# Moving the modulation chunks of one MLP into the attention loops of the second network, and loading three in chunks ahead of them

## The chip, the cores and the metric

The kernel runs on one core of a Trainium2 chip. The metric is the device time of one execution in microseconds (us). Before the change the median of three runs is 1888.85 us (1887.72 to 1895.49). One further execution was profiled; it took 1889.55 us, and the span from its first to its last instruction is 1887.6 us.

## What is computed

Two small transformer networks run one after the other on the same 256 tokens of width 1024, two layers each. Every layer is steered by a vector of six modulation parts (shift, scale and gate, for the mixer and for the MLP), which comes from the conditioning vectors alone and not from the tokens:

```python
def modulation(cvec, w_mod, b_mod):
    m = (jax.nn.silu(cvec) @ w_mod + b_mod)[..., None, :]
    return jnp.split(m, 6, axis=-1)

# first network, per layer (x: 256 tokens, cx: 256 context tokens, dropped after layer 0)
u = (rmsnorm(x, g_mix) * (1 + sc1) + sh1) @ w_in      # 1024 x 2080
x = x + ga1 * (mixers(u) @ w_out)                     # pooling, gated linear attention, attention
x = x + ga2 * squared_relu_mlp(rmsnorm(x, g_mlp) * (1 + sc2) + sh2, w_up, w_down)

# second network, per layer
mod = (c_act @ w_ada[l] + b_ada[l])[:, None, :]       # 1024 x 6144
h = rmsnorm_2(x, g_mix_pre[l]) * (1.0 + scale_a) + shift_a
y = hybrid_mixer(h, w_in[l], ...)                     # 1024 x 1956, three kinds of attention
x = x + gate_a * rmsnorm_2(y, g_mix_post[l])
h = rmsnorm_2(x, g_ffn_pre[l]) * (1.0 + scale_f) + shift_f
x = x + gate_f * rmsnorm_2(swiglu(h, w_gate_up[l], w_down[l]), g_ffn_post[l])
```

The modulation weights are 1024 x 6144 for each of the four layers. They are cut into 48 chunks of 1024 x 512, 2 MB each.

## The kernel before

**Weights and the ring.** All weights come from HBM through a ring of three slots of 2 MB in SBUF. SyncE issues the loads in one fixed order, `LOADS`, which the function `loads` writes down; `take(m)` puts the next `m` modulation chunks at a place in it. A load waits until the chunk three places before it has been read: for a modulation chunk that is a count on `m_filled`, for a layer's weight chunk a count on `slot_read`. TensorE signals `slot_read` with the first matmul without another signal after it has left the chunk (`through`, `mm`). A modulation chunk that follows a weight chunk also waits until that chunk has landed.

**Split weights.** A layer's weight chunk is used in two parts: ScalarE rounds it into the arena (`split`, L2157, into `upper`), VectorE subtracts and writes the remainder back into the slot (`split`, L1328, into `lower`). TensorE waits for both in `weights`, and each product takes three matmuls (`three`). A split of a whole chunk is one ScalarE and one VectorE instruction of 128 x 4096; in the trace they carry the lines of the helpers, L2081 and L1272. The chunk that TensorE waits for next is split by `after(...)` at a written place in the order of both engines. `split_part` does a half of a chunk.

**Modulation chunks.** They are used unsplit. `fill` (L637) takes the next chunk of `due`, waits for its slot and multiplies it into PSUM bank `MB`, with 8 matmuls in the program, which the trace shows as 16. All chunks of one of the five `BATCHES` add into the same bank at rows of their own. When a batch is complete, ScalarE copies the bank out (`sums`, to `part_sums`), TensorE brings it into columns (`mod_columns`) and VectorE stores them (`mod_columns`, `modulate`). `gate` makes the gates from `part_sums`.

**Where the fills are.** 4 at the start, 16 in the mixer of the first network's layer 0, 8 in its MLP (two in each quarter `q`, behind the up and behind the down chunks), 12 in the mixer of layer 1, and 4 in each layer of the second network (`layer2`): one ahead of everything, which waits for `x_ready` half way, one behind the third in chunk, one behind `scores(1)` and one ahead of the fourth in chunk.

**A layer of the second network.** In TensorE's order: the first fill; `normed` turns the tokens; `project` for in chunks 0 and 1; a prefix sum of the forget logs, which waits for `lf_ready`; the latents turned; `project(2, t)`; the second fill; the fox heads turned, which waits for `qa_ready`; the products with `w_uq` and `w_ukv` from `params` (loaded as `par2b`); scores 0 and 1; the third fill; the moba heads turned; the fourth fill; `project(3, t)` around two more scores. Then comes the attention loop over `j` from `AHEAD` = 4 to 15. A step does `values(j - 4)`, `weights_turned(j - 2)` and `scores(j)`; VectorE adds the mask and takes the largest (`largest`), ScalarE takes the exponents (`exponents2`). In steps 4 and 5 the mla heads are turned as well. Steps 8 to 11 hold the two halves of the split of out chunk 0 and the sums of squares, step 11 `sums`, step 12 `mod_columns`. After the loop comes the product with the out chunks.

On VectorE and ScalarE the split of in chunk 2 stands behind the statements on the latents and ahead of `lf_ready` (in `layer2`, `split(after(("in2", l, 1)))`). VectorE copies the first tile of `project(2, t)` out of its bank only behind the split of in chunk 3.

## Time and profile before

| | before |
|---|---|
| median of 3 runs | 1888.85 us |
| profiled execution, time | 1889.55 us |
| profiled execution, span | 1887.6 us |
| TensorE matmul busy | 1735.5 us, 92% |
| VectorE busy | 1073.4 us, 57% |
| ScalarE busy | 708.4 us, 38% |
| GpSimd busy | 84.1 us, 4% |
| mean granted TensorE clock | 0.948 |
| chain that ended last | PE 76%, DVE 12%, ACT 6%, DMA 3% |
| HBM read | 305.44 MB, 163 GB/s over the span |

PE is TensorE, DVE is VectorE, ACT is ScalarE, POOL is GpSimd and SP is SyncE, whose rows (SPq) are the starts of loads. A granted clock of 1.00 is 2.4 GHz and 0.50 is 1.2 GHz. Matmuls overlap in the pipeline, so the step from one start to the next is what one costs in a dense stretch, and less than its length.

### The profile page before, as it was taken

Reading aid. Unit: us, or ns where it says so; the run is one execution under the profiler, and the core shown is the slowest. Engines: PE = TensorE matmul, PEld = TensorE weight load, DVE = VectorE, ACT = ScalarE, POOL = GpSimd, SP = SyncE. Lnnn points to the kernel's source line nnn. Section 1 sums busy time; section 2 is a strip of 40 time slices with the busy share of each in tenths; the row PEclk is TensorE's granted clock in tenths of the full one; section 3 lists DMA queues with packets and bytes.
Section 4 is the critical chain, followed back from the end, with each engine's and each line's share of the span. In section 5 each row is a group of like instructions: output and inputs, shape, how many; then the busy total and the mean of one; then the engine's idle time right before and its main releaser. Section 6 shows DMA issues by size and latency. Waiting matters only on the chain.

```text
span 1887.6 us, 25837 instructions
## 1 busy us (share of the span) xinstructions
PE 1735.5 (92%) x10684; PEld 1401.8 (74%) x10684; DVE 1073.4 (57%) x1648; ACT 708.4 (38%) x892; POOL 84.1 (4%) x95
## 2 busy tenths in 40 slices
PE   4999988999999999988989997977999979779998
PEld 1886556777777777764679995665999766669996
DVE  2665556554444446754667676555666455566654
ACT  2323444421322123433544444363333334633332
POOL 0120000100000001100000001001000010010000
PEclk8999887999999999998999998988999989889999
DMA  9325970323344434358545555432555554235552
GB/s 346 112 94 213 339 246 2 112 89 135 136 156 147 140 134 146 111 196 320 201 156 178 192 194 176 155 134 80 178 187 174 182 206 153 93 112 179 179 175 93
DMA packets 172388, 309.20 MB, mean 164 GB/s; under 512 B 3280, under 2 KB 54736, under 8 KB 171632
## 3 DMA queue, kind: packets, MB, share of 16 engines
q1 hardware_dynamic: 168608, 293.98, 44.7%
q10 hardware_dynamic: 3376, 12.00, 1.7%
q8 instruction: 85, 1.39, 0.3%
q0 software_dynamic: 288, 1.57, 0.2%
q14 instruction: 31, 0.25, 0.0%
HBM read 305.44 MB, written 2.10 MB: 163 GB/s over the span
## 4 chain that ended last, share of the span: by engine, by line
PE 76%; DVE 12%; ACT 6%; DMA 3%; issue 2%; POOL 1%; DVEq 0%; ACTq 0%; POOLq 0%; SPq 0%
PE bank L584 57%; PE twin L584 16%; DVE ring_r L1272 3%; ACT arena_r L2081 3%; PE bank L593 3%; ACT arena L2081 3%; DMA ring<-in_w_mod 2%; DVE arena L1272 1%; DMA ring<-in_w_in 1%; POOL rs L2532 1%; DVE params L1272 1%; DVE arena_r L1272 0%; DVE X L1832 0%; DVE arena_r L1951 0%; ACT actT_r L2081 0%
## 5 line engine op out<-in xcount | busy, mean ns | idle before, releaser
L584 PE MATMUL bank<-arena_r 128*128 128x512 f32 (+2 forms) x2104 | 695.2, 377 | 15.4 <-DVE arena_r L1951 6.7
L1272 DVE TENSOR_TENSOR ring_r<-ring,arena_r 128x4096 fp32r<-128x4096 f32 (+4 forms) x99 | 394.4, 3984 | 206.6 <-ACT arena_r L2081 205.8
L584 PEld LDWEIGHTS bank<-arena_r 128*128 128x128 f32 x2104 | 401.4, 191 | 95.4 <-issue 8.3
L2081 ACT ACTIVATE arena_r<-ring 128x4096 fp32r<-128x4096 f32 (+4 forms) x99 | 324.1, 3274 | 382.0 <-PE bank L584 139.1
L584 PE MATMUL twin<-actT_r,arena_r 128*128 128x256 f32 x1440 | 265.0, 285 | 4.2 <-DVE arena L1354 2.4
L584 PE MATMUL bank<-ring_r,arena_r 128*128 128x512 f32 x624 | 246.4, 395 | 0.0
L584 PEld LDWEIGHTS twin<-actT_r,arena_r 128*128 128x128 f32 x1440 | 227.0, 193 | 5.6 <-issue 2.8
L584 PE MATMUL bank<-arena_r,actT_r 128*128 128x512 f32 (+3 forms) x616 | 216.4, 383 | 7.1 <-DVE ring_r L1272 3.2
L2081 ACT ACTIVATE arena<-bank 128x512 f32<-128x512 f32 (+6 forms) x190 | 90.3, 475 | 323.7 <-PE bank L584 271.6
L584 PE MATMUL twin<-actT_r,ring_r 128*128 128x256 f32 x736 | 209.1, 284 | 0.0
L584 PE MATMUL bank<-ring_r,actT_r 128*128 128x512 f32 (+3 forms) x488 | 181.0, 371 | 0.0
L584 PE MATMUL bank<-actT_r,arena_r 128*128 128x256 f32 (+1 forms) x496 | 168.4, 340 | 0.6 <-issue 0.4
L584 PE MATMUL bank<-actT_r,ring_r 128*128 128x256 f32 (+1 forms) x496 | 165.8, 334 | 0.0
L584 PEld LDWEIGHTS bank<-arena_r,actT_r 128*128 128x128 f32 x616 | 118.8, 193 | 35.4 <-issue 12.0
L584 PEld LDWEIGHTS twin<-actT_r,ring_r 128*128 128x128 f32 x736 | 142.3, 193 | 0.0
L584 PEld LDWEIGHTS bank<-ring_r,arena_r 128*128 128x128 f32 x624 | 119.5, 191 | 25.5 <-issue 1.0
L584 PE MATMUL bank<-ring,cpad 128*32 128x512 f32 x768 | 108.4, 691 | 30.0 <-DMA ring<-in_w_mod 22.3
L2532 POOL TENSOR_TENSOR rs<-ms,neghalf 128x1 f32<-128x1 f32 (+2 forms) x48 | 48.2, 1003 | 1730.7 <-DVE ms L1771 617.0
L1272 DVE TENSOR_TENSOR params<-bank,GA 128x512 f32<-128x512 f32 x76 | 52.5, 691 | 104.0 <-PE bank L584 102.7
L584 PEld LDWEIGHTS bank<-ring_r,actT_r 128*128 128x128 f32 x488 | 93.9, 192 | 14.8 <-issue 1.4
L584 PEld LDWEIGHTS bank<-actT_r,arena_r 128*128 128x128 f32 x496 | 94.1, 190 | 14.3 <-issue 4.5
L584 PEld LDWEIGHTS bank<-actT_r,ring_r 128*128 128x128 f32 x496 | 94.2, 190 | 9.4
(206 smaller groups left out, 1702.3 us busy)
## 6 DMA issues: line engine op xcount, KB each, us to landing
ring<-in_w_mod SPq DMA_DIRECT2D x24, 2048.0 KB, 9.2
ring<-in_w_ada SPq DMA_DIRECT2D x24, 2048.0 KB, 8.6
ring<-in_w_gate_up SPq DMA_DIRECT2D x44, 1024.0 KB, 7.7
ring<-in_w_down SPq DMA_DIRECT2D x20, 2048.0 KB, 7.8
ring<-in_w_up SPq DMA_DIRECT2D x16, 2048.0 KB, 7.8
ring<-in_w_in SPq DMA_DIRECT2D x12, 2048.0 KB, 8.5
ring<-in_w_out SPq DMA_DIRECT2D x8, 2048.0 KB, 8.6
ring<-in_w_down SPq DMA_DIRECT2D x8, 1792.0 KB, 7.5
```

The lines of the kernel that those rows point to most:

```text
L584: ins = nc.tensor.matmul(out_, lhsT, rhs, start=start, stop=stop)
L593: ins = nc.tensor.transpose(out_, in_, ident[0:n, 0:n])
L1272: return v.tensor_tensor(o, x, y, op)
L2081: return nc.scalar.activation(o, x, func, **kw)
L2532: nc.gpsimd.tensor_tensor(rs[:, at:at + n], ms[:, at:at + n], neghalf[:, at:at + n], ALU.pow)\
```

## The change

Eight fills leave the MLP of the first network's layer 0. In each layer of the second network the first two fills are taken out and six are put into the attention loop: two in step 4, one in each of steps 5 to 8. The batches are cut anew to fit. In the order of loads the modulation chunks leave the MLP, and in the second network in chunks 0, 1 and 2 stand in a row, then `par2b`, one modulation chunk, in chunk 3, seven modulation chunks and the out chunks. `fill` loses its argument. The copy out and the columns of the third batch move from steps 7 and 13 to steps 13 and 14 of layer 1's mixer. The split of the first out chunk in the second network moves from steps 8 and 9 to 10 and 11 on ScalarE, and from 9 and 10 to 11 and 12 on VectorE. The arithmetic, the number of fills (48) and the bytes are the same.

```diff
 NFIRST = 4
-BATCHES = [NFIRST, 16, 16, 8, 4]
+BATCHES = [NFIRST, 16, 12, 8, 8]
...
             for kind in ("up1", "down1"):
-                out += [(kind, l, 2 * q + i) for i in range(2)] + take(1 if l == 0 else 0)
+                out += [(kind, l, 2 * q + i) for i in range(2)]
     for l in range(L):
         ins = [("in2", l, c) for c in range(len(CH2))]
-        out += [("par2a", l, 0)] + ins[:1] + take(1) + ins[1:3] + [("par2b", l, 0)] + take(1) + ins[3:] + take(2)
+        out += [("par2a", l, 0)] + ins[:3] + [("par2b", l, 0)] + take(1) + ins[3:] + take(7)
...
-SUMS1, COLUMNS1, HALVES1 = [20, 7], [21, 13], [20, 12]
+SUMS1, COLUMNS1, HALVES1 = [20, 13], [21, 14], [20, 12]
...
                             if m % 2 == 1 and gates:
                                 gate(l, 5, *gates.pop(0))
-                    if l == 0:
-                        fill()
                     for half in range(2):
...
-                    if l == 0:
-                        fill()
                 through()
 
             def layer2(l):
-                fill(lambda: pe.wait_ge(x_ready, updates("par2", l)))
                 normed([0, 1], 2 * (L + l))
...
                 for t in range(TS):
                     project(2, t)
 
-                fill()
                 pe.wait_ge(qa_ready, nth(qa_ready))
...
+                    if AHEAD <= j < AHEAD + 5:
+                        fill()
+                    if j == AHEAD:
+                        fill()
                     if j == 12:
                         mod_columns(L + l + 1)
...
-                    if j in (9, 10):
-                        split_part(("out2", l, 0), j - 9)
+                    if j in (11, 12):
+                        split_part(("out2", l, 0), j - 11)
...
-                    if j in (8, 9):
-                        split_part(("out2", l, 0), j - 8)
+                    if j in (10, 11):
+                        split_part(("out2", l, 0), j - 10)
```

SyncE's order of loads, from the last down chunks of the first network's layer 1 to the first gate_up chunk of the second network. `in_w_ada` are modulation chunks, `in_w_in` in chunks, 128x388 is `par2a` and 128x2560 is `par2b`. Before:

```order
48 L548 DMA ring<-in_w_down 128x8x512 [waits slot_read] x2
49 L503 DMA params<-in_par 128x388 [waits slot_read]
50 L532 DMA ring<-in_w_in 128x8x420 [waits slot_read]
51 L527 DMA ring<-in_w_ada 128x8x512 [waits slot_read,slot_in2]
52 L532 DMA ring<-in_w_in 128x8x512 [waits slot_read] x2
53 L510 DMA params<-in_par 128x2560 [waits slot_in2,slot_read,x_ready]
54 L527 DMA ring<-in_w_ada 128x8x512 [waits m_filled,slot_in2]
55 L532 DMA ring<-in_w_in 128x8x512 [waits slot_read]
56 L527 DMA ring<-in_w_ada 128x8x512 [waits slot_read,slot_in1]
57 L527 DMA ring<-in_w_ada 128x8x512 [waits m_filled]
58 L536 DMA ring<-in_w_out 128x8x512 [waits slot_read]
```

And with the change:

```order
40 L548 DMA ring<-in_w_down 128x8x512 [waits slot_read] x2
41 L503 DMA params<-in_par 128x388 [waits slot_read]
42 L532 DMA ring<-in_w_in 128x8x420 [waits slot_read]
43 L532 DMA ring<-in_w_in 128x8x512 [waits slot_read] x2
44 L510 DMA params<-in_par 128x2560 [waits slot_in2,slot_read,x_ready]
45 L527 DMA ring<-in_w_ada 128x8x512 [waits slot_read,slot_in2]
46 L532 DMA ring<-in_w_in 128x8x512 [waits slot_read]
47 L527 DMA ring<-in_w_ada 128x8x512 [waits slot_read,slot_in1]
48 L527 DMA ring<-in_w_ada 128x8x512 [waits m_filled]
49 L527 DMA ring<-in_w_ada 128x8x512 [waits slot_read]
50 L527 DMA ring<-in_w_ada 128x8x512 [waits m_filled] x4
51 L536 DMA ring<-in_w_out 128x8x512 [waits m_filled] x2
```

In chunks 1 and 2 take the place of a modulation chunk and in chunk 1; behind in chunk 3 seven modulation chunks stand where two stood, and each of the last four, and both out chunks, wait for a fill (`m_filled`).

TensorE's order at the end of `project(3, 1)` and in steps 4 to 6 of the attention loop. `arena,zspare` and `arena,params` are the values, the rows of L593 the turned weights and heads, `twin` the scores, and `ring,cpad` a fill (8 matmuls each). Before:

```order
3908 L584 MATMUL bank<-arena_r,actT_r 128x512
3909 L584 MATMUL bank<-arena,zspare 128x65 x4
3910 L593 MATMUL bank<-cons,arena 128x128 x4
3911 L584 MATMUL twin<-params 128x256 x2
3912 L593 MATMUL bank<-cons,arena 96x128 x16
3913 L584 MATMUL bank<-arena,params 128x65 x4
3914 L593 MATMUL bank<-cons,arena 128x128 x4
3915 L584 MATMUL twin<-params 128x256 x2
3916 L593 MATMUL bank<-cons,arena 96x128 x16
3917 L584 MATMUL bank<-arena,zspare 128x65 x4
3918 L593 MATMUL bank<-cons,arena 128x128 x4
3919 L584 MATMUL twin<-arena 128x128 x4
```

And with the change:

```order
3897 L584 MATMUL bank<-arena_r,actT_r 128x512
3898 L584 MATMUL bank<-arena,zspare 128x65 x4
3899 L593 MATMUL bank<-cons,arena 128x128 x4
3900 L584 MATMUL twin<-params 128x256 x2
3901 L593 MATMUL bank<-cons,arena 96x128 x16
3902 L584 MATMUL bank<-ring,cpad 32x512 x16
3903 L584 MATMUL bank<-arena,params 128x65 x4
3904 L593 MATMUL bank<-cons,arena 128x128 x4
3905 L584 MATMUL twin<-params 128x256 x2
3906 L593 MATMUL bank<-cons,arena 96x128 x16
3907 L584 MATMUL bank<-ring,cpad 32x512 x8
3908 L584 MATMUL bank<-arena,zspare 128x65 x4
```

Two fills stand behind the mla heads of step 4, and one behind those of step 5; steps 6 to 8 have one each behind their scores.

## Rows read from the trace of the kernel before

**Rows 1.** Windows: stretch, its length, busy us by engine, granted clock, DMA share, GB/s.

```profile
379.50:713.50 334.00, 334.00 (x1515) 265.32 (x1514) 156.19 (x152) 80.84 (x63) 0.00 (x0) 1.00 0.38 133
1228.20:1245.30 17.10, 16.00 (x120) 14.09 (x121) 10.51 (x30) 10.71 (x22) 0.00 (x0) 1.00 0.95 331
1245.30:1275.20 29.90, 20.85 (x123) 18.14 (x122) 17.97 (x56) 21.24 (x39) 1.57 (x2) 0.83 0.07 23
```

**Rows 2.** Timeline of TensorE, a fill in the MLP and behind it: start, length, form, [idle before].

```profile
415.67 1.92 PE L584 MATMUL bank<-ring,cpad 128*32 128x512 f32 x16
...
745.85 1.75 PE L593 MATMUL bank<-cons,arena 128*128 128x128 f32 x12
```

**Rows 3.** Timeline of VectorE behind the MLP of the first network's layer 0.

```profile
744.78 0.75 DVE L1671 TENSOR_SCALAR arena<-X,rs 128x1024 f32<-128x1024 f32 x1 [0.66 <-POOL rs L2532]
```

**Rows 4.** Timeline of TensorE, head of the second network, layer 0.

```profile
1144.07 1.94 PE L584 MATMUL bank<-ring,cpad 128*32 128x512 f32 x8 [5.47 <-DVE X L1777]
1146.99 3.67 PE L593 MATMUL bank<-cons,arena 128*128 128x128 f32 x16 [0.98 <-DVE arena L1783]
...
1177.38 1.44 PE L584 MATMUL bank<-arena,cons 128*128 128x4 f32 x6 [5.73 <-DVE arena L1272]
...
1180.72 0.77 PE L584 MATMUL bank<-arena_r,actT_r 128*128 128x512 f32 x1 [0.52 <-DVE arena L1876]
...
1193.54 1.92 PE L584 MATMUL bank<-ring,cpad 128*32 128x512 f32 x16
1195.40 1.94 PE L593 MATMUL bank<-cons,arena 128*66 128x128 f32 x16
```

**Rows 5.** Timeline of SyncE: load starts; a length over 0.4 spans two starts.

```profile
1138.61 22.75 SPq L532 DMA_DIRECT2D ring<-in_w_in  x2
...
1177.99 0.37 SPq L532 DMA_DIRECT2D ring<-in_w_in  x1
...
1228.70 0.99 SPq L536 DMA_DIRECT2D ring<-in_w_out  x2
...
1563.76 1.23 SPq L527 DMA_DIRECT2D ring<-in_w_ada  x2
```

**Rows 6.** Timeline of ScalarE, head of the second network, layer 0.

```profile
1160.83 0.52 ACT L2081 ACTIVATE arena<-bank 128x420 f32<-128x420 f32 x1 [4.56 <-PE bank L584]
1168.97 3.62 ACT L2081 ACTIVATE arena_r<-ring 128x4096 fp32r<-128x4096 f32 x1 [7.61 <-DMA ring<-in_w_in]
...
1186.74 3.63 ACT L2081 ACTIVATE arena_r<-ring 128x4096 fp32r<-128x4096 f32 x1 [11.55 <-DMA ring<-in_w_in]
```

**Rows 7.** Timeline of VectorE, the same stretch.

```profile
1165.16 1.78 DVE L1858 SCALAR_TENSOR_TENSOR arena<-arena,rs,params 128x256 f32<-128x256 f32 x4 [1.13 <-POOL rs L2532]
...
1190.47 4.42 DVE L1272 TENSOR_TENSOR ring_r<-ring,arena_r 128x4096 fp32r<-128x4096 f32 x1 [9.44 <-ACT arena_r L2081]
```

**Rows 8.** Loads issued at 1563.76, 1564.6 and 1598.4: size, us to landing.

```profile
ring<-in_w_ada SPq DMA_DIRECT2D x1, 2048.0 KB, 8.0
...
ring<-in_w_ada SPq DMA_DIRECT2D x1, 2048.0 KB, 12.5
...
ring<-in_w_out SPq DMA_DIRECT2D x1, 2048.0 KB, 14.3
```

**Rows 9.** Timeline of TensorE, attention loop, first matmuls of steps 4, 5 and 9.

```profile
1228.26 1.08 PE L584 MATMUL bank<-arena,zspare 128*128 128x65 f32 x8 [0.79 <-issue]
...
1232.96 1.08 PE L584 MATMUL bank<-arena,params 128*128 128x65 f32 x8 [0.24 <-DVE arena L1886]
...
1245.30 1.00 PE L584 MATMUL bank<-arena,params 128*128 128x65 f32 x8
```

**Rows 10.** Timeline of ScalarE, attention loop: the copy out of a batch.

```profile
1260.25 0.60 ACT L2081 ACTIVATE part_sums<-bank 128x512 f32<-128x512 f32 x1
```

**Rows 11.** Windows at the head of layer 0, columns as in rows 1.

```profile
1144.00:1147.00 3.00, 1.95 (x9) 0.22 (x9) 0.92 (x3) 1.15 (x2) 0.55 (x1) 0.50 0.63 240
1149.00:1151.00 2.00, 1.66 (x8) 1.08 (x6) 1.86 (x5) 1.87 (x5) 1.37 (x2) 0.67 0.00 0
```

More of the change, by code:

```diff
@@ L635, in contract, with fill @@
                     mm(out_, lhs(i), rhs(i), i == 0, i == n - 1, inc if i == n - 1 else None)
-            def fill(between=None):
+            def fill():
                 if not due:
@@ L650, in fill @@
                 for i in range(KT):
-                    if between and i == 4:
-                        between()
                     g = 32 * (i % 4)
```

## The prediction

> **What bounds the kernel now.** I read the busy shares first, then windows by stage, then the timeline of TensorE at each place that the diff touches, and last the other engines and the load starts around its waits. TensorE is busy for 92% of the span, but not in every stage. In the MLP of the first network's layer 0 it is busy for all of 334 us at a granted clock of 1.00, and nothing waits there [rows 1]: a fill in it costs its full step. In steps 4 to 8 of the second network's attention loop it is busy for 16.00 of 17.10 us, so there is room for 1.1 us and no more; in the loop's rest and up to the out product it is busy for 20.85 of 29.9 us, but the change puts no fill there [rows 1]. The reader should see in this that the fills go from one stage that TensorE bounds into another one, and that the loads behind them go from a stage where the DMA share is 0.38 into one where it is 0.95 [rows 1]. The gain has to come from the heads of the second network's layers, where TensorE waits.
>
> **MLP of layer 0, eight fills less.** A fill shows as 1.92 us [rows 2], but starts 1.86 us ahead of the next matmul (1193.54 to 1195.40 in [rows 4]). Seven fills lie in the dense stretch: 7 x 1.86 = 13.0 us gained. The eighth, behind the last down chunk, is followed by in products and at 745.85 by the turning of two more tiles [rows 2], which needs VectorE's last scaled tile, done at 744.78 + 0.75 = 745.53 [rows 3]. VectorE's work there does not depend on the fill, so 0.3 us of the eighth is gained. Sum: **-13.3 us**. The loads that leave this stage were hidden.
>
> **Mixer of layer 1.** It has 12 fills before and after. The copy out of the third batch, 0.60 us [rows 10], now stands on ScalarE ahead of the second half of the split of the out chunk, near the end where TensorE waits for ScalarE. Bounds 0 and 0.6; I take **+0.4 us**, since nearly every instruction there follows closely on the last.
>
> **Head of each second-network layer.** I work it out on layer 0 and count it twice, as layer 1 has the same order. Today in chunk 2 is issued as the second start of the row at 1138.61, at 1161.0 [rows 5], ScalarE waits for it until 1168.97 [rows 6], and VectorE gets to `lf_ready` so late that TensorE idles 5.73 us up to 1177.38 [rows 4]. With the change that load needs only the last down chunk read. TensorE signals this with the first turned tile at 1146.99 [rows 4], because the fill that used to signal it is gone. It is issued at about 1147.4 and, at 8.0 us per load [rows 8], lands at 1155.4. Then the split starts when ScalarE has finished its copy, at 1161.35, and ends at 1165.0 with the same 3.62 us [rows 6]; VectorE is free at 1166.94 and takes 4.42 us more, to 1171.4 [rows 7]. TensorE is through with in chunk 1 at 1177.38 - 5.73 = 1171.65. The wait goes.
>
> What is late next is in chunk 3. Its start follows the prefix sum by 0.6 us (1177.99 [rows 5]) and now comes at 1172.3; it lands 8.75 us later (1186.74 [rows 6]), at 1181.0. From the landing to the end of VectorE's part it takes 1190.47 + 4.42 - 1186.74 = 8.15 us [rows 6, 7], to 1189.2. Only then VectorE copies the bank which the second half of the fox heads needs: 0.7 us of copy and 0.95 us of turning end at 1190.8. Today that point is at 1197.2, behind the second fill [rows 4]. `project(2, t)` needs 12.8 us from 1180.72 to 1193.54 today, starts at about 1175.0 and is through before 1187.8, so it does not set this. Head: **-6.35 us** for each layer, the 1.86 us of the second fill included. The first fill gains nothing: TensorE idles on both sides of it and then waits for the scaled tiles at 1146.99 all the same [rows 4].
>
> It does hold the clock. The clock is at 0.50 from 1144 to 1147 and rises in the window 1149 to 1151 [rows 11], some 6.3 us after TensorE began again at 1144.07. Beginning at 1146.99 it could rise as late as 1153.3, with 2 us of products at 1.2 GHz, 1 us lost. Bounds 0 and 1 us a layer; I take 0, since today the clock came back although the work in between had two gaps. The Trainium skill ("TensorE: Matmul & The Clock Gate", "Why this matters for your kernels") advises against idle gaps between bursts of matmuls, as the clock falls back. That speaks against taking this fill out; by it the sum would be 2 us higher.
>
> **Attention loop, six fills more in each layer.** Step 4 starts at 1228.26 today [rows 9], so now at 1221.9. The work itself costs 6 x 1.86 = 11.15 us. The fills of step 4 use the third and fourth chunk. The fourth goes into the slot of in chunk 3, which is signalled read by the first matmul of step 4; the start comes 0.44 us after it, as the row at 1228.70 [rows 5, 9] shows, at 1222.35. It lands at 1230.35. The next four queue behind it. Two modulation chunks issued 0.86 us apart landed after 8.0 and 12.5 us [rows 8], 5.4 us from one to the next; the second out chunk of layer 1 took 14.3 us, about 7.0 us behind its neighbour. I take 5.6, near the pair of the same kind, and keep 5.1 and 7.0 as ends. Landings: 1230.35, 1235.95, 1241.55, 1247.15, 1252.75. A step takes 1232.96 - 1228.26 = 4.7 us today with its 0.24 us of idle time, so 4.5 us without a fill in steps 4 and 5, with the mla heads; steps 6 to 8 share the 1245.30 - 1228.26 - 9.4 = 7.6 us that are left [rows 9], with 0.6 us of idle time [rows 1] 2.2 to 2.3 us each. So the first fill of step 4 ends at 1228.3 and the second waits 2.1 us; step 5 waits 0, step 6 0.8, step 7 1.5, step 8 1.4. The last fill starts at 1252.75 and step 9 at 1254.6, against 1245.30 [rows 9]: 11.15 of fills, 5.8 of new waits, less 6.35 of the head and 1.3 of idle time and rounding. Sum: **+9.3 us** for each layer.
>
> The Trainium skill ("DMA: Bandwidth & Descriptors", "Specifications") gives a core about 358 GB/s from HBM. For 2.097 MB that is an estimate of 5.86 us a chunk. By it the last chunk would land 1.0 us later and the sum would be 2 us higher.
>
> **Rest of the loop.** Out chunk 0 is issued when the fill of step 6 is done and lands behind the last modulation chunk, at 1258.4, 3.8 us into step 9. ScalarE asks for it in step 10, behind two exponents and the squares, about 8.5 us into step 9. Each later wait of SyncE is on a fill that is done by then. The list of ScalarE from step 9 to the copy of the batch is the same work as before, both split halves in it; the copy ended 15.6 us after the start of step 9 (1260.25 + 0.60 [rows 10]). Moving the halves two steps back changes their order and not the sum. I take **0**, with bounds of -4.5 us (half of the 9.05 us in which TensorE idles there [rows 1]) and +2 (about half a split on VectorE).
>
> **Sum.** -13.3 + 0.4 + 2 x 9.3 = +5.7 us on 1889.55 us, the time of the profiled execution, which is 0.7 us above the median of the runs. From the median that is 1894.6. I predict **1895 us**, 0.3% slower. The measurement of this kernel can tell 0.5%, 9.4 us, from no change: below 1879.4 is faster, above 1898.3 slower.
>
> **Rivals.**
> *The loads keep up.* At 5.1 us a chunk, or with the queue ahead of TensorE, the waits in the loop vanish: 5.8 us less per layer, 1883.5 us. For it: the pair of modulation chunks was 5.4 us apart and not 5.6 [rows 8]. Against it: step 4's second chunk cannot be issued sooner, so the wait of 2.1 us there stays unless the load takes 5.9 us instead of 8.0. Chance 0.15, of which 0.04 is faster by over 0.5%.
> *The end of the loop gets shorter.* In the longer steps 5 to 8 VectorE and ScalarE get ahead of TensorE, and half of its idle time behind step 9 goes: -9 us, 1886 us; with the first rival 1874. Against it: those engines cannot pass the scores, and the list of ScalarE behind step 9 stays. Chance 0.13, of which 0.08 is faster.
> *The loads fall behind.* The five loads in a row come 7.0 us apart, as the out chunk of layer 1 did. The last lands 5.6 us later, 11.2 us for both layers: 1906 us, slower. It decides from 6.3 us a chunk on. For it: a DMA share of 0.95 already [rows 1]. Chance 0.14.
> *The head does not gain.* The early load does nothing if the split of in chunk 2 or the statements ahead of `lf_ready` come late for another reason. Then only the second fill is gained, 4.5 us less per layer: 1904 us, slower. Against it: ScalarE sat waiting for just this load, 7.61 us [rows 6]. Chance 0.08.
> The forecast keeps 0.50, of which 0.05 lies above 1898.3.
>
> **How the numbers follow.** Faster 0.04 + 0.08 = 0.12. Slower 0.14 + 0.08 + 0.05 = 0.27. Same 0.61. The range goes from 1884, where the first rival lies, to 1904, where the fourth does; most of the third and a part of the second are left out.
>
> **What would show it.** In the new profile: (1) the MLP of layer 0 shorter by 13.0 us, still at 1.00; (2) no wait ahead of the prefix sum, and step 4 some 6.4 us sooner after the head's start; (3) waits of TensorE for modulation loads in steps 4, 6, 7 and 8, near 6 us a layer; (4) 32.7 us from step 4 to step 9; (5) 30 us from step 9 to the out product. The prediction is wrong if (3) is missing, if (5) moves by more than 3 us, or if the clock is below 1.00 in steps 4 to 8.

## The result, and the profile after

The changed kernel takes 1892.45 us (median of 21 runs, 1885.21 to 1898.71), the kernel before 1887.72 us on the same chips (21 runs, 1878.72 to 1895.49). The ratio is 1.0028, with a 95% interval of 1.0014 to 1.0041: it is slower by 0.28%, about 5.3 us (2.6 to 7.7). The prediction said 1895 us and +5.7 us, by a sum of -13.3 in the MLP and +9.3 in each layer of the second network.

The two profiled executions can't be laid over each other from their start: in thirteen profiles of this study the first gate product of the MLP came anywhere between 367.7 and 381.7 us, whatever the kernel, so all that follows is read from that product on, stage by stage.

Page of the changed kernel: span, busy time, the chain that ended last, and the group of all fills.

```profile
span 1885.7 us, 25827 instructions
PE 1722.6 (91%) x10684; PEld 1393.2 (74%) x10684; DVE 1073.1 (57%) x1648; ACT 708.6 (38%) x892; POOL 84.1 (4%) x95
PE bank L584 57%; PE twin L584 16%; DVE ring_r L1268 3%; ACT arena_r L2077 3%; PE bank L593 3%; DMA ring<-in_w_ada 2%; ACT arena L2077 2%; DMA ring<-in_w_mod 1%; DVE arena L1268 1%; POOL rs L2528 1%; DMA ring<-in_w_in 1%; DVE params L1268 1%; DVE arena_r L1268 0%; DVE X L1828 0%; ACT actT L2077 0%
L584 PE MATMUL bank<-ring,cpad 128*32 128x512 f32 x768 | 107.7, 689 | 31.0 <-DMA ring<-in_w_mod 20.3
```

The same 768 passes of fills are there; new among the lines of the chain are the 2% of waiting for `in_w_ada`, the modulation chunks of the second network.

**MLP of layer 0.** Timeline of TensorE, the first gate product and the first turned tile behind the MLP, and a window over most of it (columns as in [rows 1]).

```profile
369.19 1.02 PE L584 MATMUL bank<-part_sums,cons 128*128 128x512 f32 x2
705.29 0.38 PE L593 MATMUL twin<-cons,arena 128*128 128x128 f32 x2
```
```profile
370.00:710.00 340.00, 340.00 (x1501) 280.46 (x1500) 167.75 (x171) 86.65 (x71) 1.10 (x2) 1.00 0.26 90
```

From the one row to the other it is 336.10 us, and 350.86 in the kernel before: 14.8 us less for seven fills, at a clock of 1.00 as in [rows 1]. VectorE's scaled tile [rows 3] moved by 14.7 as well. The eighth fill stood behind these tiles and brought 0.04 us: the last tiles are turned 18.05 us behind the first one before, and 18.01 us after.

**End of layer 1's mixer.** Timeline of TensorE, the mixer's last fill and the first gate product behind the mixer, before and after.

```profile
903.64 1.92 PE L584 MATMUL bank<-ring,cpad 128*32 128x512 f32 x16
920.90 1.46 PE L584 MATMUL bank<-part_sums,cons 128*128 128x512 f32 x2
```
```profile
880.28 1.92 PE L584 MATMUL bank<-ring,cpad 128*32 128x512 f32 x16
897.99 1.42 PE L584 MATMUL bank<-part_sums,cons 128*128 128x512 f32 x2
```

It takes 17.26 us before and 17.71 after, with the batch's copy of 0.60 us now on ScalarE ahead of the second half of the split. In thirteen profiles the stretch is 17.26 us in all five with the order of before, and 17.70 or 17.71 in all eight with the changed one.

**Head of layer 0.** Timeline of TensorE; compare [rows 4].

```profile
1124.03 3.65 PE L593 MATMUL bank<-cons,arena 128*128 128x128 f32 x16 [9.38 <-DVE arena L1779]
1148.80 0.83 PE L584 MATMUL bank<-arena,cons 128*128 128x4 f32 x6
...
1166.98 1.07 PE L593 MATMUL bank<-cons,arena 128*66 128x128 f32 x8 [3.40 <-DVE arena L1877]
1167.88 10.45 PE L584 MATMUL bank<-params,arena 128*128 128x384 f32 x24
1180.02 1.92 PE L584 MATMUL bank<-ring,cpad 128*32 128x512 f32 x16
```

The 5.73 us ahead of the prefix sum are gone. In their place TensorE waits 3.40 us at the second half of the fox heads, and the 24 products with `w_uq` behind it take 10.3 us up to 1178.17, where they take 8.6 in the kernel before (1197.17 to 1205.77). Who holds TensorE there is seen on ScalarE and VectorE, the two split halves of in chunk 3; compare the last rows of [rows 6, 7].

```profile
1158.04 3.63 ACT L2077 ACTIVATE arena_r<-ring 128x4096 fp32r<-128x4096 f32 x1 [8.35 <-DMA ring<-in_w_in]
```
```profile
1161.77 4.43 DVE L1268 TENSOR_TENSOR ring_r<-ring,arena_r 128x4096 fp32r<-128x4096 f32 x1 [9.92 <-ACT arena_r L2077]
1166.23 0.69 DVE L1877 COPY arena<-bank 128x512 f32<-128x512 f32 x1
```

VectorE's half of the split stands ahead of the 0.69 us copy that the fox heads need, and ends at 1166.20.

**Attention loop of layer 0.** Timeline of TensorE: first matmul of step 4, the six fills, first matmul of steps 5, 6, 7, 8 and 9, the product that sums the batch, the out product; compare [rows 9].

```profile
1200.66 1.08 PE L584 MATMUL bank<-arena,zspare 128*128 128x65 f32 x8 [0.79 <-issue]
1205.05 1.92 PE L584 MATMUL bank<-ring,cpad 128*32 128x512 f32 x16
1209.38 3.51 PE L584 MATMUL bank<-ring,cpad 128*32 128x512 f32 x16 [2.41 <-DMA ring<-in_w_ada]
1212.83 1.11 PE L584 MATMUL bank<-arena,params 128*128 128x65 f32 x8
1217.24 1.92 PE L584 MATMUL bank<-ring,cpad 128*32 128x512 f32 x16
1219.10 1.11 PE L584 MATMUL bank<-arena,zspare 128*128 128x65 f32 x8
1221.47 1.92 PE L584 MATMUL bank<-ring,cpad 128*32 128x512 f32 x16
1223.32 1.11 PE L584 MATMUL bank<-arena,params 128*128 128x65 f32 x8
1226.86 1.92 PE L584 MATMUL bank<-ring,cpad 128*32 128x512 f32 x16 [1.09 <-DMA ring<-in_w_ada]
1228.71 1.11 PE L584 MATMUL bank<-arena,zspare 128*128 128x65 f32 x8
1232.27 1.92 PE L584 MATMUL bank<-ring,cpad 128*32 128x512 f32 x16 [1.15 <-DMA ring<-in_w_ada]
1234.13 1.11 PE L584 MATMUL bank<-arena,params 128*128 128x65 f32 x8
...
1249.85 1.89 PE L584 MATMUL bank<-cons,part_sums 128*128 128x16 f32 x8 [6.32 <-ACT part_sums L2077]
...
1265.20 0.47 PE L584 MATMUL bank<-arena_r 128*128 128x512 f32 x1 [0.84 <-DVE actT L1268]
```

Steps 4 to 9 take 33.47 us (17.04 before), with 4.65 us of waits for loads; in layer 1 it is 33.34 with 6.04. The last two load waits end 5.41 us apart (1226.86, 1232.27), but from the second fill to the last, both held up by their loads, it is 22.89 us for four chunks, 5.7 us each. The longest gap between two landings was 6.54 us, up to 1226.81. The fill behind the wait of 2.41 us is 3.5 us long and not 1.9. Windows of the `w_uq` products, of this fill, of the longest gap between two landings, and of 8.4 us at the out product (stretch, length, busy us by engine, granted clock, DMA share, GB/s):

```profile
1167.88:1178.20 10.32, 10.32 (x27) 5.39 (x26) 5.84 (x18) 2.73 (x7) 0.00 (x0) 0.83 0.22 82
1209.38:1212.83 3.45, 3.45 (x17) 0.60 (x17) 0.00 (x0) 0.00 (x0) 0.00 (x0) 0.53 1.05 390
1220.27:1226.81 6.54, 5.50 (x48) 3.75 (x46) 3.52 (x9) 2.80 (x6) 0.00 (x0) 1.00 1.05 386
1265.20:1273.60 8.40, 8.39 (x36) 6.84 (x37) 1.03 (x4) 1.47 (x1) 0.56 (x1) 1.00 0.01 2
```

The clock falls towards 1.2 GHz (0.53) behind the wait. In the longest gap the queue was no slower than elsewhere (386 GB/s): it moved 2.5 MB, the rest of the one chunk of 2.1 MB and a part of a later one. At the out product it goes the other way: the same 8.4 us of products took 10.0 in the kernel before. Its window:

```profile
1275.21:1285.21 10.00, 10.00 (x37) 7.99 (x37) 1.03 (x4) 1.47 (x1) 0.56 (x1) 0.83 0.00 0
```

All stages together, from the first gate product to TensorE's last matmul, by profiles (us):

| stage | before | after | difference | predicted |
|---|---|---|---|---|
| MLP of layer 0, gate to turned tile | 350.86 | 336.10 | -14.8 | -13.3 |
| mixer and MLP of layer 1, to the head | 416.73 | 418.74 | +2.0 | +0.4 |
| head of layer 0, to step 4 | 81.27 | 76.63 | -4.6 | -6.35 |
| step 4 to out product, layer 0 | 46.95 | 64.54 | +17.6 | +15.65 |
| out product to step 4 of layer 1 | 322.14 | 315.28 | -6.9 | -6.35 |
| step 4 to out product, layer 1 | 47.93 | 64.48 | +16.6 | +15.65 |
| to the end | 235.78 | 234.18 | -1.6 | 0 |
| sum | 1501.66 | 1509.95 | +8.3 | +5.7 |

### The profile page after: what moved, and what is told of

Same layout as the page of the kernel before. It is cut to its first block, busy times and chain, and to the rows that moved or that the text cites. A ratio compares the mean times of both kernels' runs of the same rounds, so it can differ in the third digit from the quotient of the medians.

```text
span 1885.7 us, 25827 instructions
## 1 busy us (share of the span) xinstructions
PE 1722.6 (91%) x10684; PEld 1393.2 (74%) x10684; DVE 1073.1 (57%) x1648; ACT 708.6 (38%) x892; POOL 84.1 (4%) x95
## 4 chain that ended last, share of the span: by engine, by line
PE 75%; DVE 11%; ACT 6%; DMA 5%; issue 2%; POOL 1%; DVEq 0%; SPq 0%; ACTq 0%; POOLq 0%
PE bank L584 57%; PE twin L584 16%; DVE ring_r L1268 3%; ACT arena_r L2077 3%; PE bank L593 3%; DMA ring<-in_w_ada 2%; ACT arena L2077 2%; DMA ring<-in_w_mod 1%; DVE arena L1268 1%; POOL rs L2528 1%; DMA ring<-in_w_in 1%; DVE params L1268 1%; DVE arena_r L1268 0%; DVE X L1828 0%; ACT actT L2077 0%
## 5 line engine op out<-in xcount | busy, mean ns | idle before, releaser
L584 PEld LDWEIGHTS bank<-ring_r,actT_r 128*128 128x128 f32 x488 | 92.3, 189 | 14.7 <-issue 1.4
## 6 DMA issues: line engine op xcount, KB each, us to landing
ring<-in_w_out SPq DMA_DIRECT2D x8, 2048.0 KB, 11.9
```

Source lines behind the costliest of these rows:

```text
L584: ins = nc.tensor.matmul(out_, lhsT, rhs, start=start, stop=stop)
```

## The experiments

Eleven kernels were run, each beside the kernel before. The differences below are from the ratios, unless a stretch is named. A difference between two of these kernels carries both intervals, some 5 to 7 us either way; the stretches are read from one profile each. "Head" is from the turned tiles to step 4 in layer 0, "loop" from step 4 to the out product in layers 0 and 1.

| kernel | median us | ratio to before, 95% interval | MLP | head | loop 0, loop 1 |
|---|---|---|---|---|---|
| before | 1887.72 | 1 | 350.86 | 81.27 | 46.95, 47.93 |
| changed | 1892.45 | 1.0028 (1.0014 to 1.0041) | 336.10 | 76.63 | 64.54, 64.48 |
| e1_two_in_loop | 1880.21 | 0.9961 (0.9937 to 0.9986) | 350.86 | 76.69 | 51.29, 51.22 |
| e7_two_behind_step9 | 1875.99 | 0.9932 (0.9902 to 0.9962) | 350.86 | 74.63 | 46.91, 47.93 |
| e6_one_a_step | 1885.32 | 0.9984 (0.9958 to 1.0009) | 336.10 | 74.77 | 60.16, 60.28 |
| e5_split_behind_copies | 1883.93 | 0.9983 (0.9958 to 1.0007) | 336.11 | 71.31 | 63.41, 63.18 |
| e3_half_loads | 1874.52 | 0.9939 (0.9915 to 0.9962) | 336.11 | 76.46 | 58.45, 58.17 |
| e4_two_fills_in_head | 1898.63 | 1.0071 (1.0047 to 1.0096) | 336.10 | 80.60 | 60.87, 60.96 |
| e8_two_late_and_split | 1868.44 | 0.9905 (0.9878 to 0.9933) | 350.87 | 71.39 | 47.92, 47.93 |
| e9_six_late_and_split | 1885.74 | 0.9986 (0.9964 to 1.0008) | 336.11 | 71.31 | 61.67, 62.39 |
| e2_thin_fills | 1882.47 | 0.9969 (0.9943 to 0.9994) | 345.40 | 81.55 | 46.88, 46.90 |
| e10_one_a_step_and_split | 1876.16 | 0.9941 (0.9918 to 0.9964) | 336.11 | 71.37 | 60.26, 60.16 |
| e11_five_to_ten | 1875.19 | 0.9923 (0.9893 to 0.9952) | 336.11 | 71.35 | 59.21, 59.44 |

### Two fills in the loop, with little else changed

On the kernel before:

```diff
-        out += [("par2a", l, 0)] + ins[:1] + take(1) + ins[1:3] + [("par2b", l, 0)] + take(1) + ins[3:] + take(2)
+        out += [("par2a", l, 0)] + ins[:3] + [("par2b", l, 0)] + take(1) + ins[3:] + take(3)
...
-                fill(lambda: pe.wait_ge(x_ready, updates("par2", l)))
...
-                fill()
...
+                    if j in (5, 6):
+                        fill()
```

> The kernel before with its own MLP fills and batches kept, and only the second network's part of the change made small: in chunks 0 to 2 of each layer are loaded ahead of its modulation chunks, the two fills of the head are gone, and two stand in steps 5 and 6 of its attention loop. Theory (the head gains from both, the early chunk 2 and the two removed fills; a fill in steps 4 to 9 costs its whole duration where its chunk has landed; the changed kernel's slowness is the wait for its loads): head minus 4.6 to 6.9 us a layer as in the changed kernel, fills plus 3.7 a layer, no wait for a modulation load, so 2 to 6 us less than the kernel before. Rival A (fills hide in the loop): 9 to 14 us less. Rival B (the head's gain is given back where the in chunks now crowd the loads of w_out): no less than before, 0 to plus 3 us.

It took 7.4 us less than before (2.6 to 11.9), a little over what was expected of the theory. The loops grew by 4.3 and 3.3 us for two fills, 3.7 us by their length, and no load is waited for: in steps 4 to 8 a fill costs about its length. Rival A falls with that, and rival B too: the head gained 4.6 us and it was not given back.

### The same two fills in steps 9 and 10

The only edit is `if j in (9, 10)` in place of `(5, 6)`.

> As the kernel with the two fills in steps 5 and 6, but they stand in steps 9 and 10, where TensorE runs into waits for ScalarE and VectorE. Theory (a fill costs nothing where TensorE would have waited for the other engines anyway): 9 to 13 us less than the kernel before, 6 to 8 us less than with the fills in steps 5 and 6. Rival (the fills push the part sums and the out product behind them as well, since TensorE is the engine that is late in the whole loop): the same time as with the fills in steps 5 and 6, within 2 us.

It took 12.8 us less than before, and 5.4 less than with the fills in steps 5 and 6, where the loops are 7.7 us shorter by the profiles. The loops are 46.91 and 47.93 us, with two fills more than in the kernel before, at 46.95 and 47.93. The timeline of TensorE in layer 0 of this kernel:

```profile
1244.13 1.92 PE L584 MATMUL bank<-ring,cpad 128*32 128x512 f32 x16
...
1248.33 1.92 PE L584 MATMUL bank<-ring,cpad 128*32 128x512 f32 x16
...
1257.27 1.89 PE L584 MATMUL bank<-cons,part_sums 128*128 128x16 f32 x8 [2.75 <-ACT part_sums L2081]
```

TensorE still waits for ScalarE behind the fills: they are free there. The 12.8 us are won without the MLP touched at all.

### The changed kernel's fills spread over six steps

```diff
-                    if AHEAD <= j < AHEAD + 5:
-                        fill()
-                    if j == AHEAD:
+                    if AHEAD <= j < AHEAD + 6:
                         fill()
```

> The changed kernel with the same six fills of a layer in the loop, one in each of the steps 4 to 9 where it has two in step 4 and one in each of 5 to 8. Theory (the chain of modulation loads, 5.4 to 5.6 us apart against steps of 3.2 to 3.7 us with their fill, sets when the last fill ends, so spacing them wider takes waits away): the waits for the ring in steps 4, 7 and 8 shrink from about 4.7 and 6.0 us a layer to 1 to 2, and the kernel is 3 to 8 us shorter than the changed one. Rival (the waits are only moved: every chunk lands one step too late wherever its fill stands, and the loop's end moves out by the fill in step 9): 0 to 2 us from the changed kernel.

The kernel is 8.3 us below the changed one, and the loops 4.4 and 4.2 us shorter. But the waits did not shrink to 1 to 2 us. TensorE, layer 0 of this kernel, step 4, the first fill and the last two; the wait ahead of the fourth is 1.08 us:

```profile
1206.43 1.08 PE L584 MATMUL bank<-arena,zspare 128*128 128x65 f32 x8 [0.79 <-issue]
1210.82 1.92 PE L584 MATMUL bank<-ring,cpad 128*32 128x512 f32 x16
...
1232.12 1.92 PE L584 MATMUL bank<-ring,cpad 128*32 128x512 f32 x16 [1.14 <-DMA ring<-in_w_ada]
1237.55 1.93 PE L584 MATMUL bank<-ring,cpad 128*32 128x512 f32 x16 [1.16 <-DMA ring<-in_w_ada]
```

The last fill starts 31.1 us after step 4, as in the changed kernel (1232.27 - 1200.66 = 31.6). The load chain, 5.4 to 5.8 us from one landing to the next here, pins it. What was won is the work ahead of it: now step 9's own products are done by then.

### VectorE's split behind the copies

```diff
-                split(after(("in2", l, 2)))
...
+                split(after(("in2", l, 2)))
                 largest(0)
```

> The changed kernel with one edit on VectorE's program: its half of the split of in chunk 3 stands behind its copies of the w_uq products, not ahead of the copies for the fox heads. Theory (the fox heads' second half waits 3.4 and 2.75 us on VectorE, which is held by the split of a chunk that landed 9 us after its issue; the wait also lets TensorE's clock fall, 1.7 us in layer 0): the wait of 3.4 and 2.75 us goes in both layers, and the kernel is 5 to 8 us shorter. Rival (the projections of chunk 3 wait for the split instead, since they follow the w_uq products closely): the wait moves to the first product that reads chunk 3, and the kernel stays within 2 us.

8.5 us below the changed kernel, where 5 to 8 were expected. TensorE in the head of layer 0 of this kernel, the 16 turnings of the fox heads and the 24 w_uq products in one piece:

```profile
1161.01 1.91 PE L593 MATMUL bank<-cons,arena 128*66 128x128 f32 x16
1162.76 8.76 PE L584 MATMUL bank<-params,arena 128*128 128x384 f32 x24
```

The wait is gone and the products run at full clock: the head is 5.3 us shorter in layer 0 (3.4 of wait, 1.7 of clock), and the stretch that holds layer 1's head 3.0. No projection waits for the split.

### Half the bytes in the loop's loads

```diff
+                    rows = KT // 2 if MODS.index(key) in range(35, 40) or MODS.index(key) in range(43, 48) else KT
+                    sp.dma_start(full[:, 0:rows], src[:, 0:rows]).then_inc(slot_in[i % NSLOT], 16)
...
-                    mm(MB[g:g + 32, :], c[:, i, :], w[:, i, :], at == 0 and i < 4,
+                    half = MODS.index(key) in range(35, 40) or MODS.index(key) in range(43, 48)
+                    mm(MB[g:g + 32, :], c[:, i, :], w[:, i % 4 if half else i, :], at == 0 and i < 4,
```

> The changed kernel, but the last five modulation chunks of each second-network layer are loaded with half their bytes, and their fills read the first half twice (left out: half of the weights of those ten chunks; fills, steps and queue entries are the same in number and order). Theory (the loads of 2.097 MB, 5.4 to 5.6 us apart, are what the fills wait for): the waits for the ring in the loop, 4.65 us in layer 0 with 1.6 us of half clock behind the first, and 6.04 us in layer 1, go or fall below 1 us a layer, and the kernel is 8 to 12 us shorter than the changed one. Rival (each load costs a latency from its issue, and its issue hangs on the slot that the fill before sets free, so size matters little): the waits stay above 3 us a layer, and 0 to 4 us are won.

Of the load waits in layer 0 one of 0.27 us is left, and the clock stays. The loops are 6.1 and 6.3 us shorter, 12.4 together. The time fell by more, 0.89% or 17 us, though the two intervals allow for 10; by the stages from the first gate product on, the two profiles differ by 11 us, and where the rest comes from is not in them. The rival falls: size counts. With nothing to wait for, six fills still cost 58.45 - 46.95 = 11.5 and 58.17 - 47.93 = 10.2 us, about their own 11.15.

### The head put back

```diff
-        out += [("par2a", l, 0)] + ins[:3] + [("par2b", l, 0)] + take(1) + ins[3:] + take(7)
+        out += [("par2a", l, 0)] + ins[:1] + take(1) + ins[1:3] + [("par2b", l, 0)] + take(1) + ins[3:] + take(6)
...
+                fill(lambda: pe.wait_ge(x_ready, updates("par2", l)))
...
-                    if AHEAD <= j < AHEAD + 5:
+                    if AHEAD <= j < AHEAD + 4:
```

> The changed kernel with its second network's head put back: the in chunks in the order of before, a fill at the layer's start, and five fills in the loop's steps 4 to 7 (two, one, one, one). Theory (the early in chunk 2 is what takes the wait of 5.7 us ahead of the prefix sum away, and the fill at the start is paid for by one less in the loop): that wait returns, step 4 begins 4 to 7 us later after the head's start than in the changed kernel, and one fill of 1.9 us and one load wait of 1.1 us fewer stand in the loop, so 1 to 4 us a layer, 2 to 8 us in all, slower than the changed kernel. Rival (the head's gain comes from the missing fill alone): within 2 us of the changed kernel.

8.1 us slower than the changed kernel. The wait is back (TensorE, head of layer 0):

```profile
1162.06 1.44 PE L584 MATMUL bank<-arena,cons 128*128 128x4 f32 x6 [5.57 <-DVE arena L1271]
```

The heads are 4.0 and 6.2 us longer and the loops 3.7 and 3.5 shorter: 1.86 us each for the fill, and the rest for other reasons in the two layers. In layer 0 the load waits are the same, 4.63 us, but none costs the clock (1.6 us); in layer 1 they are 4.71 us where they were 6.04. The edit puts back the load order and the first fill together, so it does not tell them apart by itself. That the load is what counts is seen on ScalarE, which waits 7.46 us for in chunk 2 in layer 0 of this kernel, as it did in the kernel before (7.61 us, [rows 6]).

### Two fills late, and the split

This is e7_two_behind_step9 with the split of e5_split_behind_copies.

> The kernel before with in chunks 0 to 2 ahead, its two head fills in steps 9 and 10 of the loop, and VectorE's half of the split of in chunk 3 behind its w_uq copies. Theory (two separate gains, both on the path: fills where TensorE idles, and the fox heads' wait): 5 to 8 us less than the kernel with the two fills in steps 9 and 10 alone, so 18 to 21 us less than the kernel before. Rival (what the head gains there is lost in the loop, as w_out's chunks and the last in chunk come no earlier): within 2 us of that kernel, so 12 to 14 us less than before.

1868.44 us, 17.9 us below the kernel before and 5.1 below the kernel with the late fills alone. By the profiles the heads are 3.2 and 2.7 us shorter than there, and one loop 1.0 us longer. The split gives less here than the 8.5 us above, as the waits that it takes away were 3.08 and 2.54 us and cost no clock. This is the lowest median of all, though its interval overlaps that of the late fills alone.

### Six fills late, and the split

`if AHEAD + 2 <= j < AHEAD + 8` sets the fills, beside the split's edit.

> The changed kernel with VectorE's split of in chunk 3 behind its w_uq copies, and the loop's six fills one a step in steps 6 to 11. Theory (the load chain ends some 31 us after step 4 begins wherever the fills stand; what counts is how little work of the loop is left behind the last fill, and TensorE waits 6 us for ScalarE's part sums there anyway): the loop and its tail shrink by 4 to 5 us a layer as with one fill a step in steps 4 to 9, and by 1 to 4 us more, the waits for the ring fall below 1 us a layer; with 8 us from the split it is 18 to 26 us below the changed kernel. Rival (the fills now meet ScalarE's and VectorE's late steps, the modulation columns in step 12 wait for the last fill, and w_out comes too late): no better than the sum of the split's 8 us and the 7 us of one fill a step, so 13 to 16 us below the changed kernel.

Neither: only 8 us below the changed kernel, no more than the split alone gives. In layer 0 TensorE waits for no load, but ScalarE is late with the batch:

```profile
1246.28 1.91 ACT L2075 ACTIVATE arena_r<-ring 128x2048 fp32r<-128x2048 f32 x1 [8.05 <-DMA ring<-in_w_out]
1252.63 0.60 ACT L2075 ACTIVATE part_sums<-bank 128x512 f32<-128x512 f32 x1
```

The late fills free the slots of the ring late, so the out chunk lands late; its split stands ahead of `part_sums` on ScalarE, and TensorE waits 9.83 us (6.32 in the changed kernel). The last experiment tests this.

### One fill a step and the split together

> The changed kernel with both edits that each took some 8 us off alone: the six fills of the loop one a step in steps 4 to 9, and VectorE's split of in chunk 3 behind its w_uq copies. Theory (they act at different places, the loop's end and the head, and add up): 15 to 19 us below the changed kernel, 0.99 to 0.995 of the kernel before. Rival (the head that ends 5 us sooner only makes the first modulation loads later against the fills, since their slots are freed by the same chunks): the waits for the ring in steps 4 to 9 grow by the 3 to 5 us a layer that the head wins, and 8 to 11 us remain.

16.4 us below the changed kernel (0.9941 against 1.0028): the gains add up, and the waits in the loop are about those of e6_one_a_step (3.4 us in each layer, 3.4 and 3.5 there).

### Six fills in steps 5 to 10

> The changed kernel with VectorE's split of in chunk 3 behind its w_uq copies, and the six fills of the loop one a step in steps 5 to 10. In the kernel with them in steps 6 to 11 ScalarE waited 8.05 us for the first w_out chunk, ahead of its part sums, and that took back what the fewer waits for modulation loads had given. Theory (each step by which the fills stand later frees the w_out chunk's slot a step of 4.2 us later, and ScalarE then waits that much longer): that wait is 1 to 4 us, step 4 to the out product 58 to 60.5 us long where it is 61.7 with steps 6 to 11 and 60.2 with steps 4 to 9, and the kernel within 3 us of the one with the fills in steps 4 to 9 and the split. Rival (the w_out chunk comes late from the chain of the six loads ahead of it, whatever the fills' steps are): ScalarE's wait is 6 to 9 us again, and step 4 to the out product 61 to 63 us.

ScalarE's wait is 4.11 us where it was 8.05 (4.20 and 8.71 in layer 1), and in e10_one_a_step_and_split, one step earlier again, there is none. So it hangs on the step in which the last fill stands, and the rival falls. The loops are 59.2 and 59.4 us, the shortest of those with six whole loads. In time this kernel and e10_one_a_step_and_split can't be told apart: the medians differ by 1.0 us.

### What a fill costs in the MLP

```diff
-                for i in range(KT):
+                for i in range(KT - 1 if thin and at > 0 else 0, KT):
...
-                        fill()
+                        fill(thin=True)
```

> The kernel before, where each of the seven fills in the MLP of the first network's layer 0 that is not the first of its batch does only the last of its 8 row-group products (left out: seven eighths of seven chunks' modulation products; the loads, waits and all other work stay). The MLP without these fills was 14.8 us shorter in the changed kernel's profile, 2.1 us a fill, where a fill's own length is 1.86 us. Theory A (a fill in the dense stretch costs its matmuls, 1.86 us, and about 0.25 us more for going from the stage's matmuls to its own and back): six thin fills keep the 0.25 us and one matmul in eight, so the MLP from its first gate to the end is 9 to 11 us shorter. Theory B (the 0.25 us comes from something in the matmuls of a fill, or from the load beside it): 11.5 to 13 us. In the kernel's time 9 to 13 us either way; the stretch is read in the trace.

Both theories missed. The kernel took 5.9 us less, and the MLP is 5.5 us shorter, six times 0.91. TensorE around a thin fill, then around a whole one in the kernel before:

```profile
458.06 0.39 PE L584 MATMUL bank<-arena_r 128*128 128x512 f32 x1
458.38 1.05 PE L584 MATMUL bank<-ring,cpad 128*32 128x512 f32 x2
459.36 0.50 PE L584 MATMUL bank<-actT_r,arena_r 128*128 128x512 f32 x1
459.69 0.40 PE L584 MATMUL bank<-arena_r 128*128 128x512 f32 x1
```
```profile
460.96 0.39 PE L584 MATMUL bank<-arena_r 128*128 128x512 f32 x1
461.28 1.92 PE L584 MATMUL bank<-ring,cpad 128*32 128x512 f32 x16
463.14 0.50 PE L584 MATMUL bank<-actT_r,arena_r 128*128 128x512 f32 x1
463.48 0.40 PE L584 MATMUL bank<-arena_r 128*128 128x512 f32 x1
```

One product alone takes 0.98 us, and eight in four column groups take 1.86: four run side by side in the time of one, so leaving out seven of eight halves the fill. Entering and leaving it cost the same in both: 0.32 and 0.33 or 0.34 us where the stage's matmuls follow each other by 0.23. In the changed kernel, where no fill stands at this place, both steps are 0.23 us (448.70, 448.93, 449.16). That is some 0.2 us a fill beside its length, as 14.76 / 7 - 1.86 = 0.25 says. The Trainium skill ("TensorEngine Tiling (Array Packing)", "Key Properties") states that changing the tiling mode drains the engine; the trace agrees, with these two steps.

## Why the prediction was right, and where it was off

- **MLP, -13.3.** The mechanism was right, the term undersized: 2.11 us a fill, not 1.86, and next to nothing for the eighth. I took a fill's price at a place where other short forms surround it, and left out what entering and leaving it costs between full-width products. Measured -14.8.
- **Mixer of layer 1, +0.4.** The term was right: the end of the mixer, where the copy of the batch now stands, is 0.44 us longer, the same in all thirteen profiles. The whole stage measured +2.0. The other 1.6 us lie in parts of it that vary by 1.7 to 4.1 us between kernels alike in them, with fills of 1.9 us beside fills of 3.6 us, which points to the clock and not to the change; the stage lies between 416.7 and 420.1 us with the order of before, and between 418.1 and 422.3 with the changed one.
- **Head, -6.35 a layer.** The wait went and in chunk 3 became what is late next; TensorE came to their second half 42.95 us after the head's start, where the prediction's working gives 42.86 (1190.8 less the 0.95 us of turning, from 1146.99). What it lacked is the clock: the wait of 3.40 us in layer 0 cost 1.7 us behind it. Measured -4.6 there; in layer 1, where the wait was 2.75 us, the head from its turned tiles to step 4 is 6.9 us shorter. In the profiles of e7_two_behind_step9 and e6_one_a_step, with waits of 3.08 and 3.22 us, the head was 1.9 to 2.0 us shorter than with 3.40. The start of the head cost no clock, as taken.
- **Loop, +15.65.** Steps 4 to 9 took 33.47 and 33.34 us against 32.7, with waits of 2.41, 0, 0, 1.09 and 1.15 us in layer 0 and 2.41, 0, 0.26, 2.22 and 1.15 in layer 1 against 2.1, 0, 0.8, 1.5 and 1.4. The four chunks behind the first wait took 22.89 us, where the prediction has 22.4 (4 x 5.6): most landed 5.4 us apart and one 6.5, so 5.6 was a fair mean. The Trainium skill ("DMA: Bandwidth & Descriptors", "Specifications") puts a core's HBM limit near 358 GB/s, an estimate of 5.86 us a chunk; here the trace shows 386 to 390 GB/s in the windows and 5.7 us in the mean, so the measurement decides. The part missed in layer 0 is again the clock: 1.6 us in the fill behind the wait of 2.41 us. I had named a clock below 1.00 in steps 4 to 8 as what would make the prediction wrong; it fell, for one fill, and was not priced. The Trainium skill ("TensorE: Matmul & The Clock Gate", "Why this matters for your kernels") advises against idle gaps between bursts of matmuls, and I weighed that at the head's start alone, where the gap cost nothing. The trace agrees with it behind the waits of 3.40 and 2.41 us in layer 0, and shows no such cost behind those of 2.75 and 2.41 us in layer 1.
- **Rest of the loop, 0.** It took 31.07 us against 29.91 in layer 0 and 31.14 against 30.89 in layer 1: +1.2 and +0.25, inside the bounds. The copy of the batch ends 15.67 us after the start of step 9, and 15.55 in the kernel before, as taken. The second rival (this end gets shorter) falls: ScalarE's list is what TensorE waits for, 6.32 us, and e9_six_late_and_split and e11_five_to_ten show that it grows when the out chunk comes late.
- **The sum.** By the stages +8.3 us, by the timed runs +5.3 (2.6 to 7.7). The prediction's +5.7 came near the timed value with errors of both signs, and that it came so near is in part luck: 1.5 us more won in the MLP, and 5 us or so lost to clock and the loops' ends in the second network. The clock at the out product gave 1.6 us in each layer. In layer 1 that is the last stretch's -1.6; in layer 0 smaller lapses of the clock took it back before the next head. The profile of one execution is not sharper than that.
- **Rivals.** Loads keep up: false, e3_half_loads shows what that would have given, 12.4 us in the loops. Loads fall behind at 7.0 us: false at 5.7. Its price came from a pair of loads that were not alone: a load of 1.05 MB for gate_up was started at 1598.83, 0.4 us behind the second out chunk, and in the 6.8 us between the two landings the queue moved 2.6 MB at 376 GB/s, more than the one chunk of 2.1 MB. Head doesn't gain: false, e4_two_fills_in_head.

Why a change with so much gain in it moved little: the MLP gives 14.8 us, and the six fills of each loop cost 11.5 and 10.2 us with no load to wait for, 21.7 together. Eight of these twelve come from the MLP, and by 1.81 us a fill they cost 14.5. The heads give 11.5 us back (4.6 and 6.9), and load waits and clock in the loops take 12.4, what e3_half_loads was shorter by. Moving fills from one stage that TensorE bounds to another is worth nothing; e7_two_behind_step9 and e8_two_late_and_split show that the gain of the second network needs none of it.

## What to carry to other kernels

Filler work moved between two stages that the same engine bounds only changes the place of its cost: look first for the stretch in which that engine waits anyway (here steps 9 and 10, where two fills cost nothing), and fill that and no more. When filler brings its own loads, the load chain pins the last piece, so place as much of the stage's own work as there is ahead of it, and follow the ring one turn further: the slot freed late is the next stage's load (8.05 us on ScalarE). When a wait is removed, look at what stands in the program order ahead of the next one; here one split moved behind small copies gave 8.5 us.

## What the hardware showed

- Four products of 32 output columns in four column groups take 0.93 us together and one alone 0.98.
- Going into such products from full-width ones and out again cost about 0.2 us.
- Loads of 2.097 MB in a row landed 5.42 us apart, and one in four 6.5 us behind the last, with the queue at 386 or 387 GB/s in each of these gaps. So a gap between two landings is no measure of the queue's speed unless the bytes moved in it are looked at.
- Waits of 2.4 to 3.5 us on TensorE cost the clock in some places and not in others: behind 2.41 us in layer 0 of the changed kernel a fill took 3.5 us, behind 2.41 us in layer 1 1.9 us; behind 3.26, 3.40 and 3.46 us the w_uq products took 10.3 us, behind 3.08 and 3.22 us 8.6. So one profile settles no such term to better than 1.7 us.
